# State-space scan in two halves of the states and two segments of the chunks, with a correction by powers

**Profile.** One profiled execution on the slowest core, in us unless ns is written; L12 is line 12 of the kernel. 1 busy time (PEld: TensorE's weight loads), 2 busy tenths in 40 slices (PEclk: granted clock), 3 DMA queues, 4 the chain that ended last, 5 costly groups with the idle time before them and its releaser, 6 DMA issues.

```text
span 1407.2 us, 18719 instructions
## 1 busy us (share of the span) xinstructions
PE 1241.5 (88%) x6818; PEld 994.2 (71%) x6818; DVE 1108.5 (79%) x1138; ACT 757.1 (54%) x739; POOL 109.6 (8%) x125
## 2 busy tenths in 40 slices
PE   6938699989566596899999999999999999999994
PEld 3533577778455475788888888888888888888883
DVE  8375889987544537499799899898897997997996
ACT  1241333343111444377677677676776776776772
POOL 0313710000000001640000000000000000000000
PEclk9979899999765588799999999999999999999997
DMA  8445689998697454299799799799799797897960
GB/s 319 134 181 90 223 295 332 284 331 281 202 384 303 184 209 165 71 377 366 304 378 363 299 376 369 297 368 371 306 373 369 294 377 313 358 363 301 379 239 31
DMA packets 73501, 406.64 MB, mean 289 GB/s; under 512 B 8816, under 2 KB 23920, under 8 KB 27888
## 3 DMA queue, kind: packets, MB, share of 16 engines
q1 hardware_dynamic: 67824, 376.69, 69.2%
q0 software_dynamic: 5632, 29.37, 7.3%
HBM read 382.43 MB, written 23.59 MB: 289 GB/s over the span
## 4 chain that ended last, share of the span: by engine, by line
PE 68%; DVE 16%; issue 5%; DMA 5%; ACT 5%; SPq 1%; DVEq 0%; ACTq 0%
PE ps L564 19%; PE ps L566 19%; PE ps L565 19%; DVE mem L1210 6%; PE ps L706 3%; DVE ffn_wl L1439 2%; DMA mem<-in_ffn_w 2%; ACT wh L615 2%; PE ps L861 2%; PE ps L583 1%; DVE res L1217 1%; DMA mem<-in_s_bt 1%; PE ps L768 1%; DVE sg L1210 1%; DMA mem<-in_w_in 1%
## 5 line engine op out<-in xcount | busy, mean ns | idle before, releaser
L637 DVE TENSOR_TENSOR wl<-mem,wh 128x2048 fp32r<-128x2048 f32 x266 | 609.4, 2294 | 73.4 <-ACT wh L615 72.4
L615 ACT CAST wh<-mem 128x2048 fp32r<-128x2048 f32 x266 | 507.7, 1912 | 127.4 <-PE ps L566 127.3
L564 PE MATMUL ps<-wh,xl 128*128 128x512 f32 x704 | 281.4, 400 | 2.9 <-DVE xl L1446 1.6
L566 PE MATMUL ps<-wh,xh 128*128 128x512 f32 x704 | 274.9, 390 | 0.0
L565 PE MATMUL ps<-wl,xh 128*128 128x512 f32 x704 | 274.2, 390 | 0.0
L564 PEld LDWEIGHTS ps<-wh,xl 128*128 128x128 f32 x704 | 132.1, 188 | 29.8 <-issue 4.7
L566 PEld LDWEIGHTS ps<-wh,xh 128*128 128x128 f32 x704 | 132.1, 188 | 28.6
L565 PEld LDWEIGHTS ps<-wl,xh 128*128 128x128 f32 x704 | 132.4, 188 | 25.3
L564 PE MATMUL ps<-wh,hTl 128*128 128x512 f32 x352 | 137.9, 392 | 2.0 <-DVE hTl L652 2.0
L566 PE MATMUL ps<-wh,hTh 128*128 128x512 f32 x352 | 137.3, 390 | 0.0
L565 PE MATMUL ps<-wl,hTh 128*128 128x512 f32 x352 | 137.0, 389 | 0.0
(11 more groups left out here) (237 smaller groups left out, 1524.3 us busy)
## 6 DMA issues: line engine op xcount, KB each, us to landing
mem<-in_moe_w SPq DMA_DIRECT2D x266, 1024.0 KB, 6.7
mem<-in_ffn_w SPq DMA_DIRECT2D x33, 1024.0 KB, 8.8
w_d<-mem SPq DMA_DIRECT2D x8, 1152.0 KB, 8.4
mem<-w_d SPq DMA_DIRECT2D x8, 1152.0 KB, 6.2
mem<-q_d POOLq DMA_DIRECT2D x8, 1024.0 KB, 17.5
mem<-in_s_bt POOLq DMA_DIRECT2D x8, 1024.0 KB, 10.9
w_d<-mem POOLq DMA_DIRECT2D x8, 1024.0 KB, 9.7
mem<-w_d SPq DMA_DIRECT2D x8, 1024.0 KB, 8.3
```

Of the source, the lines that this page charges most:

```text
L564: pe.matmul(o, ll, rh, start=start, stop=False)
L566: return pe.matmul(o, lh, rh, start=False, stop=stop)
L615: act.copy(wh[:, j, :], ring[:, slot, :]).then_inc(s["gu_hi" if j < 2 else "dn_hi"], 1)
L637: dve.tensor_tensor(wl[:, j, :], ring[:, slot, :], wh[:, j, :].bitcast(F32), ALU.subtract).then_inc(s["gu_lo" if j < 2 else "dn_lo"], 1)
```

**Old kernel.**

| what | value |
|---|---|
| time, median of 3 runs | 1411.13 us (1408.43 to 1412.29) |
| the profiled execution's own time | 1409.12 us |
| span of the profile | 1407.2 us |
| busy: PE, DVE, ACT, POOL | 1241.5, 1108.5, 757.1, 109.6 us |
| chain that ended last, by engine | PE 68%, DVE 16%, issue 5%, DMA 5%, ACT 5% |
| granted TensorE clock, mean | 0.925 of full speed |

**Reference program.**

```python
def mixer_c(x, lam_re, lam_im, log_dt, b_re, b_im, c_re, c_im, d_skip, w_val, w_gate):
    u = x.astype(jnp.float32).reshape(Bsz, S, S5_GROUPS, S5_GROUP)
    y = d_skip.astype(jnp.float32) * u
    for direction, reverse in ((0, False), (1, True)):
        ...
        lam_bar = jnp.exp(lam * dt)
        b_bar = ((lam_bar - 1.0) / lam)[..., None] * bmat
        bu = jnp.einsum('gpc,bsgc->bsgp', b_bar, uc)
        a = jnp.broadcast_to(lam_bar, (1, S, S5_GROUPS, S5_STATE))
        _, states = lax.associative_scan(_ssm_combine, (a, bu), reverse=reverse, axis=1)
        y = y + jnp.einsum('gcp,bsgp->bsgc', cmat, states).real
    y = jax.nn.gelu(y.reshape(Bsz, S, D_MODEL)).astype(x.dtype)
    return (y @ w_val) * jax.nn.sigmoid(y @ w_gate)
```

**Change tried.** The states are laid out in two halves (tiles k 0 to 3, and 4 to 7). For each half the recurrence runs in two segments of 16 chunks side by side, the second one from a zero state, in 15 steps; then the second segment's chunks get the state at the end of the first one times the powers 1 to 15 of the transition (`A8`), in four products and four additions over 15 chunks. The powers are computed by GpSimd after the layer's input tile is ready (2 copies and 24 operations). The scan of a half starts when its tiles' chunk inputs are in `S`, and its y tiles may start when that half is done. ScalarE copies the reversed states half by half and loads the gelu's table ahead of the first copy; VectorE takes over the high part of tiles 4 to 7. The low parts of tiles 0 to 3 stand in VectorE's order after both scans.

```diff
+SEG = 16
...
-        a8 = sbuf("a8", [2, 2, 2, 2 * HT])
+        a8 = sbuf("a8", [2, 2, 2, 2, HT])
...
         Tb = mem[:, 4 * ITEM:8 * ITEM].rearrange("z (k g n) -> z k g n", k=KT, g=8)
         glu_l = [over_mem(f"glu_l{i}", i * ITEM, [ITEM]) for i in range(GLU_ITEMS)]
-        S = r(NC + 1, 2, 2, 2 * HT)
-        SR = U.rearrange("z a b -> z (a b)").rearrange("z (n r t) -> z n r t", n=NC, r=2)
-        glu_h = [over_mem(f"glu_h{x}", r.at + x * ITEM, [ITEM]) for x in range(2)]
-        pd = sg[:].rearrange("z a b -> z (a b)")[:, 0:16 * HT].rearrange("z (o i t) -> z o i t", o=2, i=2)
+        S = r(2, NC + 1, 2, 2, HT)
+        SR = U.rearrange("z a b -> z (a b)").rearrange("z (h n r t) -> z h n r t", h=2, n=NC, r=2)
+        glu_h = [over_mem("glu_h1", r.at, [ITEM])]
+        A8 = r(2, 2, SEG, 2, HT)
+        fix = r(SEG - 1, 2 * HT)
+        glu_h.insert(0, over_mem("glu_h0", r.at, [ITEM]))
+        pd = sg[:].rearrange("z a b -> z (a b)")[:, 0:16 * HT].rearrange("z (o s i t) -> z o s i t", o=2, s=2, i=2)
...
             gu_used gu_hi gu_lo dn_hi dn_lo silu_ok h_ok tr_ps hT_hi hT_lo down_ok
             hot_ok gath_ps xe_hi xe_lo scat_ps scat_sb y_hi_ok y_lo_ok put_ps acc_ok sel_ok rank_ps route_ok 
-            u_ps u_sb wk_in0 wk_in1 wk_in2 wk_in3 wk_in4 wk_in5 wk_in6 wk_in7 t_in t_used
+            u_ps u_sb a8_ok wk_in0 wk_in1 wk_in2 wk_in3 wk_in4 wk_in5 wk_in6 wk_in7 t_in t_used
             s_sb fix_ok sr_ok y_ps y_g yt_ps yt_sb
...
             pool.wait_ge(s["w2_out"], 16 * KT)
             pool.wait_ge(s["t_out"], 16 * L * KT)
+            pool.wait_ge(s["ffn_tile"], MT)
+            for x in range(2):
+                pstep(pool.tensor_copy(A8[:, :, x, 0], a8[:, :, x, 0]))
+            for lo in (1, 2, 4, 8):
+                n = min(lo, SEG - 1 - lo)
+                a_r, a_i = (A8[:, :, x, 0:n].rearrange("z h m d t -> z h m (d t)") for x in range(2))
+                m_r, m_i = (A8[:, :, x, lo - 1].rearrange("z h d t -> z h (d t)").unsqueeze(2)
+                            .to_broadcast([P, 2, n, 2 * HT]) for x in range(2))
+                o_r, o_i = (A8[:, :, x, lo:lo + n].rearrange("z h m d t -> z h m (d t)") for x in range(2))
+                f = fix.rearrange("z a b -> z (a b)")[:, 0:n * 4 * HT].rearrange("z (h m t) -> z h m t", h=2, m=n)
+                pstep(pool.tensor_tensor(o_r, a_r, m_r, ALU.mult))
+                pstep(pool.tensor_tensor(f, a_i, m_i, ALU.mult))
+                pstep(pool.tensor_tensor(o_r, o_r, f, ALU.subtract))
+                pstep(pool.tensor_tensor(o_i, a_r, m_i, ALU.mult))
+                pstep(pool.tensor_tensor(f, a_i, m_r, ALU.mult))
+                pstep(pool.tensor_tensor(o_i, o_i, f, ALU.add))
+            pool.sem_inc(s["a8_ok"], 1)
             ln_params(2)
...
                             for g2 in range(2):
                                 g = slice(64 * g2, 64 * g2 + 64)
-                                mm = pe.matmul(y_at(k, p, g2), (SR[g, :, ri] if d else S[g, 0:NC, ri, 0])[:, :, k * PR + p],
+                                mm = pe.matmul(y_at(k, p, g2), (SR[g, k // 4, :, ri] if d else S[g, k // 4, 0:NC, ri, 0])[:, :, k % 4 * PR + p],
                                                w2v[g, ri, d, p, lo:lo + P], start=False, stop=d + ri == 2,
...
                     pe.wait_ge(s["y_g"], 4 * (k - 1))
                 from_states(k)
-                if k:
+                if k % 4:
                     turn_y(pe, k - 1)
-            turn_y(pe, KT - 1)
+                if k % 4 == 3:
+                    turn_y(pe, k)
...
             return copy(at[:, q], ps[:, q, :].rearrange("z (g k n) -> z g k n", g=2, k=KT))
-        def copy_y(act, k):
-            act.wait_ge(s["yt_ps"], k + 1)
-            act.copy(yh[:, k, :].rearrange("z (n i) -> z i n", i=L),
+        def copy_y(copy, eng, k):
+            eng.wait_ge(s["yt_ps"], k + 1)
+            copy(yh[:, k, :].rearrange("z (n i) -> z i n", i=L),
                      ps[:, YT[k % 4], 0:SEQ].rearrange("z (i n) -> z i n", i=L)).then_inc(s["yt_sb"], 1)
...
                     src = ps[:, 6 + k % 2, d * 256:(d + 1) * 256].rearrange("z (r p n) -> z n r p", r=2, p=PR)
                     at = slice(1, NC + 1) if d == 0 else slice(NC, 0, -1)
-                    act.copy(S[:, at, :, d, k * PR:(k + 1) * PR], src).then_inc(s["s_sb"], 1)
+                    act.copy(S[:, k // 4, at, :, d, k % 4 * PR:(k % 4 + 1) * PR], src).then_inc(s["s_sb"], 1)
+            act.wait_ge(s["a8_ok"], 1)
             glu_high(act, 0)
+            act.preload_act_table(ACT.Gelu_apprx_tanh)
             act.wait_ge(s["t_used"], 1)
-            for half in range(2):
+
+            def turn_states(half):
                 act.wait_ge(s["fix_ok"], half + 1)
-                ts_ = slice(half * HT, (half + 1) * HT)
-                act.copy(SR[:, :, :, ts_], S[:, slice(NC - 1, None, -1), :, 1, ts_]).then_inc(s["sr_ok"], 1)
+                act.copy(SR[:, half], S[:, half, slice(NC - 1, None, -1), :, 1]).then_inc(s["sr_ok"], 1)
             for k in range(KT):
+                if k % 4 == 0:
+                    turn_states(k // 4)
                 act.wait_ge(s["y_ps"], k + 1)
...
                     dst = yk[0:NC, k % 2].rearrange("z i (p g c) -> z i p g c", p=PR, g=2)[:, :, p]
                     act.activation(dst, src, ACT.Gelu_apprx_tanh).then_inc(s["y_g"], 1)
-                if k >= 1:
-                    copy_y(act, k - 1)
-            copy_y(act, KT - 1)
+                if 1 <= k < 4:
+                    copy_y(act.copy, act, k - 1)
+                if k == 3:
+                    copy_y(act.copy, act, 3)
             glu_high(act, 1)
...
             dve.wait_ge(s["w1_out"], 16 * KT)
-            step(dve.memset(S[:, 0], 0.0))
+            step(dve.memset(S[:, :, 0], 0.0))
             dve.wait_ge(s["u_ps"], 1)
             for q in range(2, 4):
                 copy_U(dve.tensor_copy, q).then_inc(s["u_sb"], 1)
-            dve.wait_ge(s["s_sb"], 2 * KT)
-            a8v = a8[:].rearrange("z o i d t -> z o (i d t)")
-            for i in range(1, NC - 1):
-
-                now = S[:, i].rearrange("z r d t -> z (r d t)").unsqueeze(1).to_broadcast([P, 2, 8 * HT])
-                tt(pd.rearrange("z o i t -> z o (i t)"), a8v, now, MUL)
-                nxt = S[:, i + 1].rearrange("z r d t -> z r (d t)")
-                for x in range(2):
-                    tt(nxt, nxt, pd[:, :, x], ADD)
-            dve.sem_inc(s["fix_ok"], 2)
+            n = SEG - 1
+            for half in range(2):
+                dve.wait_ge(s["s_sb"], (half + 1) * KT)
+                a8v = a8[:, half].rearrange("z o i d t -> z o (i d t)").unsqueeze(2).to_broadcast([P, 2, 2, 4 * HT])
+                for i in range(1, SEG):
+
+                    now = S[:, half, slice(i, i + SEG + 1, SEG)].rearrange("z s r d t -> z s (r d t)")
+                    tt(pd.rearrange("z o s i t -> z o s (i t)"), a8v,
+                       now.unsqueeze(1).to_broadcast([P, 2, 2, 4 * HT]), MUL)
+                    nxt = S[:, half, slice(i + 1, i + SEG + 2, SEG)].rearrange("z s r d t -> z s r (d t)")
+                    for x in range(2):
+                        tt(nxt, nxt, pd[:, :, :, x].rearrange("z o s t -> z s o t"), ADD)
+
+                if half == 0:
+                    dve.wait_ge(s["a8_ok"], 1)
+                for ri, x, o, op in ((0, 0, 0, ADD), (1, 1, 0, SUB_), (1, 0, 1, ADD), (0, 1, 1, ADD)):
+
+                    tt(fix, A8[:, half, x, 0:n].rearrange("z n d t -> z n (d t)"),
+                       S[:, half, SEG, ri].rearrange("z d t -> z (d t)").unsqueeze(1).to_broadcast([P, n, 2 * HT]), MUL)
+                    out_ = S[:, half, SEG + 1:2 * SEG, o].rearrange("z n d t -> z n (d t)")
+                    tt(out_, out_, fix, op)
+                dve.sem_inc(s["fix_ok"], 1)
...
             def y_low(k):
+                if k >= 4:
+                    copy_y(dve.tensor_copy, dve, k)
                 dve.wait_ge(s["yt_sb"], k + 1)
...
                                   ).then_inc(s["glu_lo"], 1)
+            for k in range(KT // 2):
+                y_low(k)
             glu_low(0)
-            for k in range(KT):
+            for k in range(KT // 2, KT):
                 y_low(k)
             glu_low(1)
             for c in range(GLU_CH - 1):
...
```

More of the change, by code:

```diff
@@ L1315, in _ @@
             for d in range(2):
-                a8v = a8[:, :, :, d].rearrange("z a b (k p) -> z a b k p", k=KT)
+                a8v = a8[:, :, :, :, d].rearrange("z h a b (k p) -> z h a b k p", k=KT // 2)
                 for o, i, x, sgn in ((0, 0, 0, 1.0), (0, 1, 1, -1.0), (1, 0, 1, 1.0), (1, 1, 0, 1.0)):
-                    ts(a8v[:, o, i], pav[:, x, :, d, :, L], sgn, None, MUL)
+                    ts(a8v[:, :, o, i], pav[:, x, :, d, :, L].rearrange("z (h k) p -> z h k p", h=2), sgn, None, MUL)
             for x in range(2):
```

**Effect.** The kernel now needs 1.3% less time.

The changed kernel takes 1391.4 us (median of 4 runs, 1390.99 to 1396.15) where the kernel before takes 1410.06 us (1408.43 to 1412.29). The ratio is 0.987 with a 95% interval of 0.9847 to 0.9893: faster by 1.3%, 18.7 us between the medians. The profiled execution took 1391.6 us, with a span of 1389.7 us and a mean granted clock of 0.935. The ratios given with the experiments compare with more executions of the kernel before: 20, with a median of 1411.0 us; one more, at 1934.01 us and a granted clock of 0.615, is a slow one and left out.

What follows compares the result with a forecast made beforehand. It took engines taking turns from first chunk inputs to the GLU as the limit: halves done at 448 and 470 us, plus 15 us, start the GLU at 485 instead of 500.7, minus 16: 1395 us, range 1390 to 1401.

Steps and rivals of the forecast that it cites:

- the mechanism: Between first chunk inputs and GLU: y tiles 0 to 3 run under the second half's scan; GLU starts 16 us sooner.
- The scan's length: VectorE's scan: 15 steps of 1.11 us, 16.6 us, plus a correction of 5.5 us, so 22.1 us a half.
- its way to the other side: Scan steps: four-level two-segment patterns take 1.9 instead of 1.11 us, 24 us more, kernel 1419 us; chance of slower 0.03.
- The claim that the scan ends 3 us earlier: End of VectorE's scan: second half done at 470 us, barely 3 us earlier than before.
- The powers: GpSimd's powers: some 5,400 elements at 2.9 ns, about 20 us from 405, ready at about 425, before VectorE wants them at 442.
- The tail: Behind the second half's scan: reversed copy 1.15 us, y tiles 4 to 7 at 3.1 each, 1.5 for a split; 15 us.
- the last split: End of the stretch before the GLU: the last tile's split, put at 1.5 us.
- The GLU's unchanged length: From the GLU's first matmul on: GLU and experts are PE's and follow unchanged.

**Why the prediction was right, and which of its terms were off.**

The forecast was 1395 us with a range of 1390 to 1401; the kernel takes 1391.4 us, 18.7 less than before where 16 less were forecast. In the stretch that the forecast is about, from the first chunk inputs to the GLU's first matmul, the mechanism was right and the end was hit almost exactly, 484.62 us where 485 was said; but that closeness is luck. The scan ended 2.6 us later than forecast and the tail behind it was 3.1 us shorter, and the two misses cancel. Of the remaining 2.7 us, 1.4 lie in the GLU, which the change leaves alone, and 1.2 between the medians and the two profiled executions.

**The main cause is overlap.** Before, TensorE's chunk inputs, VectorE's scan and the y tiles of TensorE and ScalarE ran one after the other. With the states in halves, the first scan runs under the second half of the chunk inputs, and y tiles 0 to 3 under the second scan. From the profiles, the scan starts 12.95 instead of 27.32 us after the first chunk input (-14.4), and the GLU follows 11.98 instead of 27.65 us after the last reversed copies may start (-15.7, of which 2.5 are a clock that rose, see the tail below). The price is a scan of 45.9 instead of 33.5 us (+12.4), of which two corrections of 5.51 us are the largest part. Each overlap is nearly as large as the net gain, and taking either away undoes it: with the y tiles held back until both scans were done the kernel took 1410.2 us (ratio to before 0.9995, interval 0.9978 to 1.0012), with the first scan held back until all chunk inputs were there 1410.05 us (0.9988, 0.9973 to 1.0003). In the profiles either one puts the GLU 14.6 us further behind the norm. Where the y tiles were held back, the clock also stayed low in the tail, so not all of that loss is overlap.

**The scan's length: right in kind, 1.4 us short.** The prediction kept 1.11 us for a step over two segments and put the correction at 5.5 us; the steps measured 1.11 us and the correction 5.51. So its way to the other side, two-segment steps of 1.9 us and 24 us more of scan, did not come. It held that a half takes 22.1 us. The first did (22.2 us from 426.78 to 448.98), the second took 23.6. With the y tiles held back the second scan also took 22.2 us, and with them under it but the first scan started late it took 23.5, so it is the y tiles' work under the scan that costs 1.4 us. VectorE's products show 1.2 of it, in the groups by shape of the second scan (busy us, mean ns, idle before), in the changed kernel:

```profile
L1237 DVE TENSOR_TENSOR mem<-mem,sg 128x128 f32<-128x128 f32 x30 | 8.8, 293 | 1.0
L1237 DVE TENSOR_TENSOR sg<-a,mem 128x256 f32<-128x256 f32 x15 | 7.6, 507 | 0.6
```

and in the one with the y tiles held back:

```profile
L1237 DVE TENSOR_TENSOR mem<-mem,sg 128x128 f32<-128x128 f32 x30 | 8.7, 292 | 1.0
L1237 DVE TENSOR_TENSOR sg<-a,mem 128x256 f32<-128x256 f32 x15 | 6.4, 425 | 0.5
```

The sums keep their length and the products grow from 425 to 507 ns in the mean, by single ones of 0.8 us. GpSimd is idle then; what those wait for is not known.

**The claim that the scan ends 3 us earlier was wrong.** It put the end at 470 us; the last reversed copy could start at 472.64, against 473.04 before. Counted from the norm, nothing was won: 82.29 us after and 82.35 before. Of the 2.6 us that the forecast was short, 0.9 are the later start (426.78 instead of 425.9 us, since the first chunk input came 1.6 us later and some of the chunk inputs then ran at the higher clock), 0.1 the first half and 1.5 the second.

**The powers: free where VectorE waits for them, but not in the norm.** The prediction put 20 us of GpSimd work behind the norm, ready at 425 us, and found it free. It was ready at 413.3 us, long before VectorE's first correction at 443.47. It took 21.5 us, but it began at 392 us, beside VectorE's norm, whose operation of 1024 elements then took up to 1.83 instead of 1.28 us; with the powers started after the norm they took 18.1 us. So the forecast length is near the measured one by two misses: 448 elements took 1.13 us, or 2.5 ns each instead of 2.9, and the collision was left out. The step missed is the semaphore: it reports matmuls, not the normed tokens. Starting the powers after the norm brought the operation back to 1.29 us and the first chunk input 1.5 us nearer the norm's statistics (21.98 instead of 23.48 us), yet the GLU began after the same 94.27 us, because the chunk inputs ran at 1.2 GHz throughout in that run. Without the preload they also ran at 1.2 GHz throughout, with the powers beside the norm: there the first scan step came 37.65 us after the norm's statistics, against 36.58 with the powers after the norm. So the collision costs 1.1 us at the same clock.

The Trainium skill, "SBUF — State Buffer", "Who interferes with whom", says that a VectorE instruction with two inputs in SBUF contends with a GpSimd instruction that reads SBUF. This trace agrees in kind: the slow VectorE operations read their tensors from SBUF, and GpSimd's own product of 64 elements took 1.15 us beside them. With the powers after the norm such a product took 0.29 us:

```profile
403.59 0.29 POOL L537 TENSOR_TENSOR mem<-mem 128x64 f32<-128x64 f32 x1
```

Which of the two is held up differs. With the first scan held back, the VectorE operation began 0.17 us ahead of GpSimd's and kept its length:

```profile
390.45 1.28 DVE L1244 SCALAR_TENSOR_TENSOR res<-res,mv,lnp 128x1024 f32<-128x1024 f32 x1 [0.16 <-DVE ln_s L1241]
390.62 1.27 POOL L537 TENSOR_TENSOR mem<-mem 128x64 f32<-128x64 f32 x1
```

**The tail: 15 us forecast, 12.0 measured.** The prediction added up a reversed copy of 1.15 us, four tiles of 3.1 and 1.5 for the last split. They measured 1.34, 9.3 in all for the four tiles, and 1.4: the term that was off is the tiles'. Its 3.1 us came from the kernel before, where a turn took 1.06 us and the clock was at 0.50. In the changed kernel the clock rose inside the tail. The granted clock is the number after POOL's, before and then after:

```profile
489.00:497.00 8.00, 8.00 (x213) 6.72 (x198) 1.86 (x3) 6.59 (x14) 0.00 (x0) 0.50 0.70 293
```

```profile
472.60:476.00 3.40, 3.15 (x107) 2.69 (x114) 3.31 (x5) 2.05 (x3) 0.00 (x0) 0.50 0.81 337
476.00:480.00 4.00, 3.99 (x140) 3.29 (x130) 3.63 (x4) 3.25 (x10) 0.00 (x0) 0.84 0.05 20
480.00:484.00 4.00, 2.21 (x73) 1.82 (x61) 2.91 (x6) 3.58 (x7) 0.00 (x0) 1.00 0.01 4
```

A turn took 0.68 us there, and the turns of the four tiles began at 476.90, 478.94, 480.84 and 482.57. With the y tiles held back, the same four tiles came last at a clock of 0.50, and from their first turn to the GLU it was 10.25 us against 7.72 here: 2.5 of the 3.1 us are the clock's. The other 0.6 are the prediction's own count. It gave the last tile 3.1 us like the others, but with no further tile's products in between its turn begins 1.8 us after the one before, in the kernel before too (496.46 and 498.27). The high parts moved to VectorE bring some 0.4 us at the higher clock (tail 12.34 us with them on ScalarE). At the lower one they bring nothing: 10.25 us with them on VectorE, 10.11 in the kernel before.

The table load of 1.28 us stood in the tail before, where the first turn came 3.8 us after tile 0's products on the reversed states began; tile 4's comes 2.9 us after them in the changed kernel. It is off this path because tile 0's gelu now runs under the second scan, and not because of the preload: without that the tail was 11.72 us. The Trainium skill, "ScalarE activation tables: per-element evaluation and per-set limits", "What a function is on this engine", gives 1283 ns for such a load; this trace's 1.28 us agrees.

**The GLU's unchanged length: nearly.** From its first matmul to the experts it is 1.4 us shorter in the changed kernel's profile (89.00 against 90.39 us). With the same code from there on it was 88.95 us with the powers after the norm and 89.26 with halves alone, but 90.80 to 91.06 in the other four profiles. It varies from run to run and is not the change's.

**What the segments are worth.** Halves alone, each in 30 steps and with no powers, took 1397.6 us (1394.35 to 1405.17), 6.2 more than the changed kernel. In the profiles halves alone bring 9.8 of the 15.7 us between the norm and the GLU, and segments with their correction the rest: a half takes 30 steps of 0.85 us against 15 of 1.11 and a correction of 5.51.

**What to carry to other kernels.**

When engines take turns on a serial stage, cutting its data into two independent halves can be worth more than shortening the serial work: here the scan grew by 12 us and the stretch around it still shrank by 16. Add up both ends of the overlap against its price, since losing one end alone loses the gain. Where work is handed to GpSimd, look at what its semaphore really reports and what VectorE does from that moment on.

**What the runs showed of the hardware that was not expected.**

- VectorE and GpSimd, each reading SBUF, held each other up: up to 1.83 instead of 1.28 us for 1024 elements on VectorE, up to 1.27 instead of 0.29 us for 64 elements on GpSimd. In one case, where the VectorE operation began 0.17 us ahead, it kept its 1.28 us and GpSimd's took 1.27.
- TensorE's clock in these stages is not the same for the same work, nor for the same busy share. With four tiles in the tail it rose from 0.50 to 1.00 some 4 us in. With eight tiles in a row it stayed at 0.50 for all 28 us, with TensorE busy 8.0 of 8 us in the kernel before and 10.5 of 12 with the y tiles held back. Ahead of those two tails TensorE had stood idle for 29.6 and 26.2 us, ahead of the six that rose for 5.7 to 10.5; that this decides it is not shown. The chunk inputs of the changed kernel count as busy for 25.8 of 25.8 us at a mean granted clock of 0.54. They began at 1.00 there and at 0.50 in the kernel with the first scan held back, whose code is the same up to there. The clock moves a stage here by 1 to 3 us.
- With the y tiles running beside it, single VectorE products of 256 elements took 0.8 us instead of 0.42; the cause is open.
